# Delta rule's inverse: only the half of the columns that a level changes

## The diff under test

At level l with s = 2^l, the columns are seen as groups of 2s. In V a level changes only the first s columns of each group, in U only the second s. The second and third product now compute these 64 columns alone, into 64 packed columns of PSUM per head, and the copies write them back to their places in U and V in runs of s. The first product does so at levels 4 to 6; at levels 1 to 3 it stays at 128 columns. Z of levels 4 and 5 has tiles of its own, whose other half is set to the identity once; Z of levels 1 to 3 shares the place of vn; Z of level 6 is 64 columns wide and is the stationary operand of its third product, whose result is written on 64 partitions. The masks of levels 4 to 6 are 64 columns wide. The float work tile Fp now lies over U and V. The places in the engines' orders are unchanged.

```diff
         else:
             sel[32, xx] = 1.0
 
-    lm = np.zeros((128, 7 * 128), np.float32)
+    lm = []
     for l in range(7):
         n = 1 << l
         m = ((i[:, None] // (2 * n)) == (i[None, :] // (2 * n))) & ((i[:, None] % (2 * n)) >= n) & ((i[None, :] % (2 * n)) < n)
         z = np.eye(128) - m
-        lm[:, l * 128:(l + 1) * 128] = z.T if l == 0 else z
-    return c, sel, lm
+        if l > 3:
+            z = z.reshape(128, 64 // n, 2, n)[:, :, 0, :].reshape(128, 64)
+        lm.append(z.T if l == 0 else z)
+    return c, sel, np.ascontiguousarray(np.concatenate(lm, axis=1), dtype=np.float32)
 
 
 class Sig:
...
 
 def r4(u):
     return u[:, 0:512].rearrange("p (h i) -> p h i", h=4)
+
+
+def half(x, l, bit):
+    return x.rearrange("p h (n two s) -> p h n two s", two=2, s=1 << l)[:, :, :, bit, :]
+
+
+def half1(x, l, bit):
+    return x.rearrange("p (n two s) -> p n two s", two=2, s=1 << l)[:, :, bit, :]
+
+
+def packed(x, l):
+    return x.rearrange("p h (n s) -> p h n s", s=1 << l)
+
+
+def packed1(x, l):
+    return x.rearrange("p (n s) -> p n s", s=1 << l)
 
 
 def col4(c):
...
         szt = v3(sb("szt", NB * 512, BF16), NB, 512)
         xnb = [sb(f"xnb{i}", D) for i in range(2)]
 
-        rN = sb("rN", 14592, BF16)
+        rN = sb("rN", 13408, BF16)
+        Zl = [[r4(sb(f"Z{j}{l}", 512, BF16)) for l in (4, 5)] for j in range(2)]
         rA = sb("rA", 7680, BF16)
         rF = sb("rF", 8192, BF16)
         rH = sb("rH", NPAIR * T, BF16)
...
                 return r[:, off // 2:off // 2 + 2 * n].bitcast(F32)
             return r[:, off // 2:off // 2 + n]
 
-        names = ["ktl", "vR", "kd", "qd", "Aqk", "G", "U", "V", "Z", "vn"]
+        names = ["ktl", "vR", "kd", "qd", "Aqk", "G", "U", "V", "vn"]
         dset = []
         for j in range(2):
-            o = 14592 * j
+            o = 13408 * j
             d = {n: r4(at_byte(rN, o + 1024 * i, 512, BF16)) for i, n in enumerate(names)}
-            d["F"] = r4(at_byte(rN, o + 10240, 512, F32))
-            d["F1"] = r4(at_byte(rN, o + 12288, 512, F32))
-            d["Fp"] = r4(at_byte(rN, o + 8192, 512, F32))
+            d["F"] = r4(at_byte(rN, o + 9216, 512, F32))
+            d["Z6"] = v3(at_byte(rN, o + 8192, 256, BF16), 4, 64)
+            d["F1"] = r4(at_byte(rN, o + 11264, 512, F32))
+            d["Fp"] = r4(at_byte(rN, o + 6144, 512, F32))
             for i, n in enumerate(["gc", "tail", "glb", "ss", "rs"]):
-                d[n] = at_byte(rN, o + 14336 + 16 * i, 4, F32)
+                d[n] = at_byte(rN, o + 13312 + 16 * i, 4, F32)
             dset.append(d)
         sc = [v3(at_byte(rA, 2048 * i, 512, F32), 2, 256) for i in range(2)]
         P = v3(at_byte(rA, 4096, 2048, BF16), 8, 256)
...
                         i = pe.transpose(out=p[:, hs[h]], in_=S["U"][:, h, :], identity=identb)
                     i.then_inc(*PD.up("at"))
                 elif 5 <= ph < 17:
-                    l, half = divmod(ph - 5, 2)
+                    l, second = divmod(ph - 5, 2)
                     l += 1
-                    if half == 0:
+                    Z = Zl[j][l - 4] if l in (4, 5) else S["vn"] if l < 4 else S["Z6"]
+                    if second == 0:
                         p = bank(f"y{l}", VD.at(f"z{l}", n))
                         w.wait_ge(*(AD.at(f"v{l - 1}", n) if l > 1 else VD.at("V1", n)))
                         for h in range(4):
-                            i = mm(out=p[:, hs[h]], lhsT=S["G"][:, h, :], rhs=S["V"][:, h, :], start=True, stop=True)
+                            if l < 4:
+                                i = mm(out=p[:, hs[h]], lhsT=S["G"][:, h, :], rhs=S["V"][:, h, :], start=True, stop=True)
+                            else:
+                                i = mm(out=packed1(p[:, 64 * h:64 * h + 64], l), lhsT=S["G"][:, h, :], rhs=half1(S["V"][:, h, :], l, 0), start=True, stop=True)
                         i.then_inc(*PD.up(f"y{l}"))
                     else:
                         if l < 6:
...
                     l = (ph - 5) // 2 + 1
                     if l < 6 and part == 0:
                         w.wait_ge(*PD.at(f"v{l}", n))
-                        fn(out=S["V"], in_=pb(f"v{l}"), func=AF.Copy).then_inc(*AD.up(f"v{l}"))
+                        fn(out=half(S["V"], l, 0), in_=packed(v3(ps[2 * j + DN_PAR[f"v{l}"]][:, 0:256], 4, 64), l), func=AF.Copy).then_inc(*AD.up(f"v{l}"))
                     elif l % 2 == 0:
                         w.wait_ge(*PD.at(f"u{l}", n))
-                        fn(out=S["U"], in_=pb(f"u{l}"), func=AF.Copy).then_inc(*AD.up(f"u{l}"))
+                        p = v3(ps[2 * j + DN_PAR[f"u{l}"]][:, 0:256], 4, 64)
+                        if l == 6:
+                            fn(out=S["U"][0:64, :, 64:128], in_=p[0:64, :, :], func=AF.Copy).then_inc(*AD.up(f"u{l}"))
+                        else:
+                            fn(out=half(S["U"], l, 1), in_=packed(p, l), func=AF.Copy).then_inc(*AD.up(f"u{l}"))
                 elif ph == 19:
                     w.wait_ge(*VD.at("st", n))
                     fn(out=Sbf[(g + 1) % 2], in_=Sst, func=AF.Copy).then_inc(*AD.up("sbf"))
...
                 if v == 0:
                     w.wait_ge(d_vec, 64)
                     cp(out=identb, in_=ident).then_inc(*V_set.up("ident"))
+                    w.wait_ge(*V_set.at("ident"))
+                    for Z in Zl[0] + Zl[1]:
+                        i = cp(out=Z, in_=identb.unsqueeze(1).to_broadcast([128, 4, 128]))
+                    i.then_inc(*V_zi.up("i"))
                     dve.memset(ap=ones1, constant=1.0).then_inc(*V_set.up("ones"))
                     w.wait_ge(d_vec, 64)
                     ts(out=nsink, in0=rowb[:, 8:16], scalar1=-1.0, scalar2=None, op0=ALU.mult).then_inc(*V_set.up("nsink"))
...
                     w.wait_ge(*PD.at("at", n))
                     cp(out=S["V"], in_=r4(ps[2 * j + DN_PAR["at"]].bitcast(BF16))).then_inc(*VD.up("V1"))
                 elif 5 <= ph < 17:
-                    l, half = divmod(ph - 5, 2)
+                    l, second = divmod(ph - 5, 2)
                     l += 1
-                    if half == 0:
+                    p = v3(ps[2 * j + DN_PAR[f"u{l}" if second else f"y{l}"]][:, 0:256], 4, 64)
+                    if second == 0:
                         w.wait_ge(*PD.at(f"y{l}", n))
                         w.wait_ge(*V_set.at("mk"))
-                        tt(out=S["Z"], in0=pb(f"y{l}"), in1=mk[:, l, :].unsqueeze(1).to_broadcast([128, 4, 128]), op=ALU.mult).then_inc(*VD.up(f"z{l}"))
+                        if l < 4:
+                            i = tt(out=S["vn"], in0=pb(f"y{l}"), in1=mk[:, 128 * l:128 * l + 128].unsqueeze(1).to_broadcast([128, 4, 128]), op=ALU.mult)
+                        else:
+                            m = mk[:, 256 + 64 * l:320 + 64 * l].unsqueeze(1).to_broadcast([128, 4, 64])
+                            if l == 6:
+                                i = tt(out=S["Z6"], in0=p, in1=m, op=ALU.mult)
+                            else:
+                                w.wait_ge(*V_zi.at("i"))
+                                i = tt(out=half(Zl[j][l - 4], l, 0), in0=packed(p, l), in1=packed(m, l), op=ALU.mult)
+                        i.then_inc(*VD.up(f"z{l}"))
                     elif l % 2:
                         w.wait_ge(*PD.at(f"u{l}", n))
-                        cp(out=S["U"], in_=pb(f"u{l}")).then_inc(*VD.up(f"u{l}"))
+                        cp(out=half(S["U"], l, 1), in_=packed(p, l)).then_inc(*VD.up(f"u{l}"))
                 elif ph == 17:
                     w.wait_ge(*PD.at("kS", n))
                     w.wait_ge(*VD.at("vR", n))
```

More of the change, by code:

```diff
@@ L28 @@
 C_ID, C_U, C_M2, C_J, NCONST = 0, 128, 256, 384, 512
+NMASK = 4 * 128 + 3 * 64
 NX = 384
@@ L631, in build_program @@
     selc = dram("selc", [33, NX])
-    lmask = dram("lmask", [128, 7 * 128])
+    lmask = dram("lmask", [128, NMASK])
     out = dram("out", [NSEQ, SEQ, D], kind="ExternalOutput")
@@ L651, in build_program @@
         identb = sb("identb", 128, BF16)[:, :]
-        mk = v3(sb("mk", 7 * 128, BF16), 7, 128)
+        mk = sb("mk", NMASK, BF16)[:, :]
         ones1 = sb("ones1", 2, BF16)[:, 0:1]
@@ L750, in build_program @@
         raug = at_byte(rN, 11264, 8, F32)
-        lm_st = at_byte(rN, 13312, 7 * 128, F32)
+        lm_st = at_byte(rN, 13312, NMASK, F32)
         psall = st.enter_context(nc.psum_tensor("ps", [128, 4096], F32))
@@ L803, in build_program @@
         A_g, V_g = sig("a_g", "e", "l"), sig("v_g", "b", "a", "m", "g")
+        V_zi = sig("v_zi", "i")
         P_cv, A_cv = sig("p_cv", "c"), sig("a_cv", "c")
@@ L1120, in dn @@
                             for h in range(4):
-                                i = mm(out=p[:, hs[h]], lhsT=S["U"][:, h, :], rhs=S["Z"][:, h, :], start=True, stop=True)
+                                i = mm(out=packed1(p[:, 64 * h:64 * h + 64], l), lhsT=S["U"][:, h, :], rhs=half1(Z[:, h, :], l, 0), start=True, stop=True)
                             i.then_inc(*PD.up(f"v{l}"))
```

(9 more changed lines are left out.)

## What the kernel has to compute

```python
lower = jnp.where(strict, jnp.einsum('bhncd,bhnmd->bhncm', k_beta, k) * decay, 0.0)
rhs = jnp.concatenate([v_beta, k_beta * eg], axis=-1)
sol = lax.linalg.triangular_solve(eye + lower, rhs, left_side=True, lower=True)
```

## The kernel as it stood

| | before |
|---|---|
| time, median of 2 runs | 2555.99 us (2553.76 to 2558.23) |
| profiled execution, its time | 2563.25 us |
| its span, slowest core | 2561.7 us (cores 2533.5 to 2561.7) |
| granted TensorE clock, that core | 0.935 |
| TensorE matmuls busy | 2248.4 us, 88% |
| VectorE busy | 1627.0 us, 64% |
| ScalarE busy | 1434.4 us, 56% |
| GpSimd busy | 1280.7 us, 50% |
| chain that ended last | TensorE 67%, VectorE 11%, issue 7%, DMA 7%, ScalarE 4%, GpSimd 3% |

### One profiled run, no edit

The page is one execution under the profiler, slowest core; times in us unless marked ns, Lnnn a source line. Parts: engine busy times, 40 slices in busy tenths (PEclk is TensorE's granted clock), DMA queues, the critical chain, the costliest instruction groups (busy, mean ns, idle before and its releaser), DMA issues.

```text
span 2561.7 us, 48045 instructions; the slowest of 8 cores (2533.5 to 2561.7 us)
## 1 busy us (share of the span) xinstructions
PE 2248.4 (88%) x14138; PEld 1203.9 (47%) x14138; DVE 1627.0 (64%) x3198; ACT 1434.4 (56%) x3216; POOL 1280.7 (50%) x1309
## 2 busy tenths in 40 slices
PE   4766878898789998999989998999989998998796
PEld 2344434454344553555445554555455554554343
DVE  1664547755387566875688566866688567864272
ACT  2443456844378544764578545764578446753371
POOL 1333245652376635663476525763466526653463
PEclk9878988999889998999989998999989998998898
DMA  9951773587837866465523344334523443333342
GB/s 178 161 100 40 159 120 50 100 159 181 202 79 180 193 199 189 124 170 185 170 99 117 130 144 163 108 120 141 185 95 116 136 160 121 116 112 112 132 149 90
DMA packets 60440, 351.26 MB, mean 137 GB/s; under 512 B 6899, under 2 KB 8092, under 8 KB 33308
## 3 DMA queue, kind: packets, MB, share of 16 engines
q1 hardware_dynamic: 46652, 257.69, 29.4%
q0 software_dynamic: 13536, 90.49, 21.2%
HBM read 390.39 MB, written 48.26 MB: 171 GB/s over the span
## 4 chain that ended last, share of the span: by engine, by line
PE 67%; DVE 11%; issue 7%; DMA 7%; ACT 4%; POOL 3%; DVEq 0%; ACTq 0%; SPq 0%; POOLq 0%
PE ps L968 33%; PE ps L1226 11%; PE ps L1203 3%; PE ps L1176 2%; DMA wr<-wts 2%; DMA rN<-escr 2%; DVE ps L1688 2%; DMA wsc_md<-wr 2%; DVE rA L1684 2%; PE ps L1190 2%; PE ps L1111 2%; PE ps L1125 2%; PE ps L1013 1%; PE ps L1121 1%; PE ps L1087 1%
## 5 line engine op out<-in xcount | busy, mean ns | idle before, releaser
L968 PE MATMUL ps<-uT,wr 128*128 128x512 bf16 x4928 | 1139.2, 382 | 30.7 <-DVE rA L1649 6.2
L968 PEld LDWEIGHTS ps<-uT,wr 128*128 128x128 bf16 x4928 | 469.4, 98 | 562.4 <-issue 64.8
L1226 PE MATMUL ps<-wr,rH 128*128 128x512 bf16 x1408 | 324.2, 379 | 0.4 <-DVE rF L1848 0.4
L2058 POOL TENSOR_TENSOR rF<-rF 128x511 f32<-128x511 f32 x176 | 222.9, 1269 | 141.1 <-DVE rF L1848 106.1
L2050 POOL TENSOR_TENSOR rH<-rF 128x512 bf16<-128x512 f32 x176 | 223.6, 1271 | 120.4 <-ACT rF L1501 112.3
L1649 DVE SCALAR_TENSOR_TENSOR rA<-ps,vec,rA 128x509 f32<-128x509 f32 (+2 forms) x288 | 211.9, 747 | 74.4 <-ACT hdn L1348 54.3
L1226 PEld LDWEIGHTS ps<-wr,rH 128*128 128x128 bf16 x1408 | 133.7, 98 | 139.9 <-issue 1.8
L2043 POOL TENSOR_TENSOR xh<-xh,rH 128x512 f32<-128x512 f32 x128 | 166.1, 1318 | 35.3 <-DVE rH L1827 32.8
L1770 DVE TENSOR_TENSOR rN<-ps,mk 128x512 bf16<-128x512 f32 x192 | 130.1, 685 | 73.6 <-PE ps L1111 73.1
L1487 ACT ACTIVATE rF<-ps,vec 128x510 f32<-128x510 f32 x176 | 121.6, 691 | 68.6 <-POOL rH L2050 40.3
L2030 POOL TENSOR_TENSOR rH<-rH 128x512 bf16<-128x512 f32 x64 | 73.8, 1154 | 165.2 <-DVE rH L1806 159.6
(11 more groups left out here) (225 smaller groups left out, 4177.7 us busy)
## 6 DMA issues: line engine op xcount, KB each, us to landing
wr<-wsc_up SPq DMA_DIRECT2D x61, 1024.0 KB, 5.1
wr<-wts POOLq DMA_DIRECT2D x54, 1024.0 KB, 12.3
wr<-wsc_dn SPq DMA_DIRECT2D x22, 1024.0 KB, 4.9
wr<-wts POOLq DMA_DIRECT2D x25, 768.0 KB, 11.3
wr<-wsc_ma SPq DMA_DIRECT2D x22, 768.0 KB, 4.6
wr<-wsc_md SPq DMA_DIRECT2D x22, 768.0 KB, 5.2
xh<-x SPq DMA_DIRECT2D x32, 512.0 KB, 5.7
out<-xh SPq DMA_DIRECT2D x32, 512.0 KB, 4.8
```

What stands on the lines that cost most here:

```text
L968: i = mm(out=p, lhsT=wu[:, kc, c0:c0 + 128], rhs=uT[t % 2][:, kc, :], start=kc == 0, stop=kc == KC - 1)
L1226: i = mm(out=p, lhsT=hidT[:, fc, blk(b)], rhs=wd[:, f, :], start=fc == 0, stop=fc == NPAIR - 1)
L2058: tt(out=acc, in0=acc, in1=fft[pr % 2][:, 1:T], op=ALU.add).then_inc(*G_up.up("v"))
```

## Expected

The prediction took the kernel to be bound by TensorE. From 2556 us it took off 47 for halved columns and 4 for shorter VectorE and ScalarE work, added 6 for remaining gaps: 2511 us, range 2490 to 2540.

## Measured

Run time went down by 1.1%.

The changed kernel took 2525.29 us, median of two executions (2522.73 and 2527.85), against 2555.99 us: 30.7 us less, ratio 0.9885 with a 95% interval of 0.9847 to 0.9923. In a second comparison the same kernel had a ratio of 0.9857 (0.9827 to 0.9888). It is faster by a little over 1%, inside the band of 2%.

The account below looks back on a forecast made before the run.

Parts of the forecast that it names:

- 47 us off TensorE: Inverse's three products: 1792 matmuls halved from 128 to 64 columns each shed about 26 ns, 47 us in all.
- 4 us for shorter work of VectorE and ScalarE: Products and copies around the inverse shrink, VectorE's by 51 us; little is on the path, so 4 us counted.
- The danger it named: Operands in short runs, two of every four elements at level 1, stream at the old rate or worse, giving 2570 us.
- the gain that the remaining gaps would swallow: Remaining TensorE idle gaps, set by weight transfers and other stages, would take back perhaps 6 us.
- The stretch of 60 us that the forecast read: Profile stretch where the inverse runs: TensorE busy 58.17 of 60 us, read as TensorE bounding the kernel.
- the granted clock could raise the gain to 50 us: With the granted clock at a mean of 0.935, the 47 us from TensorE's halved columns could be 50 us.
- the band of 2% that had the largest chance: Whole kernel's time within 2% of before: chance 0.62, against 0.34 for faster and 0.04 for slower.

## Afterwards

### Why the prediction was right or wrong

The main cause of the outcome: TensorE streams 64 columns in place of 128 in 1792 matmuls, and TensorE is what the kernel waits for. With the shorter products and copies of VectorE and ScalarE made as long as before, the kernel took 2536.3 us against 2558.7 (ratio 0.9917, 95% interval 0.9895 to 0.9940); with the short copies and full products, 2554.3 (ratio 0.9974, 0.9962 to 0.9985); with both, 2525.0 (0.9857, 0.9827 to 0.9888). TensorE's busy time in the inverse's three products fell from 208.7 to 163.4 us. About 22 us of the 34 come with the shorter products alone; the rest comes only with the shorter copies, which bring 4 us by themselves and 11 on top of the shorter products.

- The forecast took 47 us off TensorE, from a step of 55 ns at 128 columns and 29 ns at 64. TensorE's busy time there fell by 45.3 us, its matmuls' own steps in the whole kernel (start to start, waits taken out) by 48 to 51 us, and the step was 29 to 31 ns at every level. Right.
- It counted 4 us for shorter work of VectorE and ScalarE, 50 us each, as off the path. By themselves they brought 4.4 us by the medians, 6.7 by the ratio. That is the size it gave; but on top of the halved columns they were worth 11 us (2536.3 to 2525.0), where the waits next to the inverse's products were 12 us shorter with them (94 to 82 us).
- The danger it named, short runs of two elements streaming at the old rate, did not come: the products step by 30 to 31 ns at runs of 2, VectorE's copies written in runs take 417 ns where a contiguous 256-wide cast took 421, and ScalarE's into V take 383 to 390 ns at every length of run from 2 to 32.
- It took 6 us for the gain that the remaining gaps would swallow, those of weight transfers and of other stages; no row stood behind the figure. This is the term that missed, in size and in place. The sum without it was 47 + 4 = 51 us; the two comparisons of the whole change gave 31 and 34 us by the medians, so 17 to 20 us were swallowed. The old gaps swallowed nothing: read from the starts of neighbouring matmuls, TensorE's waits away from the inverse were 362 us before and 355 and 361 after. New waits came up next to the inverse's own products, 82 us where it had been 67.5, and with the copies kept long these waits were 94 us, with full columns and short copies 69. The likely reason is that the fixed orders did not move, so that a TensorE that comes sooner waits for VectorE and ScalarE; the copies' part of it is shown by these figures, the orders' part is argued. The stretch of 60 us that the forecast read, with TensorE busy for 58.17, did not show how little room the rest of the inverse had.
- It said that the granted clock could raise the gain to 50 us. The clock moved the other way: from 0.937 to 0.933 as a mean over cores. The time lost to it, (1 - clock) times span, went from 160 to 169 us. None of the added loss is in the matmuls' own steps: at 1.2 GHz these took 165 us before and 162 and 157 after, while the waits at this level went from 122 to 132 and 135 us. So the lower clock took nothing from the matmuls themselves.
- The time of 2525.29 us lay in the range 2490 to 2540 and in the band of 2% that had the largest chance; the point of 2511 us was 14 us too low, by the size of the swallowed term: 17 to 20 us where 6 were counted.

The Trainium skill, page "TensorE: Matmul & The Clock Gate", section "What's actually happening", has the clock gate follow how busy TensorE has been. More waits at the lower level (122 us before, 132 and 135 after) fit that. The busy share of the whole span hardly changed, though: 87.7% before (2238.7 of 2551.9 us), 87.6% and 87.4% after. So the direction agrees, and no run shows that the new waits are the reason.

What stays open: how much of the 15 us of new waits new places in the engine orders would give back. It wasn't tried. Why the clock is lower with halved columns is open too.

### What to carry to other kernels

Halve the moving columns of small matmuls on the engine that the kernel waits for: from 128 to 64 columns each gave back 26 of 55 ns here, even with strided operands in short runs. Price it from the starts of neighbouring matmuls in the timeline, not from the mean length (221 to 195 ns). In a kernel with fixed engine orders, count the engines that feed the shortened work: here some 48 us shed from the matmuls brought 31 to 37 us together with shorter copies, and 21 to 22 us with the copies as long as before. The saving on the engines that were not waited for (50 us each) brought 4 to 7 us by itself and 11 on top of the halved columns.

### What the runs showed of the hardware

A product whose moving operand is read in runs of two bf16 elements, with gaps as long, cost TensorE hardly more than a contiguous one: 30 to 31 ns for 64 columns against 29. VectorE wrote runs of 2, 8 and 32 elements at the price of a contiguous 256-wide cast (417 and 421 ns), and ScalarE's copies took 383 to 400 ns, with no order by the length of run (384 at runs of 2, 388 at 32). The granted clock was lower by 0.004 on average in the kernels with fewer columns, at a nearly equal busy share, and the added time at 1.2 GHz lay in waits. In one execution a die spent part of its time at 0.81 of the full clock; the other four profiles show only 1.2 and 2.4 GHz.
